# A hybrid decoder layer on eight cores: new recurrent states from ScalarE's copies in the output stage, and 12 identity products at the second norm

## What was changed

The step `states` gets a part for ScalarE, which copies both banks of sums into the new tiles `state_sums`; `new_states` goes from the output stage into the last stage and reads these copies instead of the banks. The third number of `FILLERS` goes from 21 to 12. Besides, several steps change places: the load of the own rows one slab later, the copies of memory keys and of the recurrence's values later on ScalarE, the turned keys of earlier rows (`pre_k`) and the levels, the early square root (`root`, 1), and three more steps in `MOVED`, among them the split of slab 34 (the weights of `up_hg1`), which ScalarE now does right behind the rest of slab 33.

```diff
-FILLERS = [0, 0, 21, 6]
-OWN_AFTER = 1
+FILLERS = [0, 0, 12, 6]
+OWN_AFTER = 2
 AFTER = {
-    "memK": [[("ev", "memK"), ("std", 4, 5), ("stats", "own"), ("inv", 4, 5), ("norm", "own")], [("stats", 0),
+    "memK": [[("std", 4, 5), ("stats", "own"), ("inv", 4, 5), ("norm", "own")], [("stats", 0), ("ev", "memK"),
               ("stats", 1)]],
...
-    "hi": [[], [("kv_prev",), ("pre_v", 0), ("turn", "kv"), ("xT", 1), ("norm", 2), ("ev", "hi")]],
-    "hq": [[("ev", "hq"), ("sw_scores",)], [("sw_norm",), ("xT", 2), ("pre_v", 1)]],
+    "hi": [[], [("kv_prev",), ("pre_v", 0), ("turn", "kv"), ("xT", 1), ("norm", 2)]],
+    "hq": [[("ev", "hq"), ("ev", "hi"), ("sw_scores",)], [("sw_norm",), ("xT", 2), ("pre_v", 1)]],
...
-    "gate_sw1": [[("pre_g", 0), ("pairs", 0), ("ev", "gate_sw0")], [("level", 0), ("pre_f", 1), ("filler", 0)]],
-    "gate_mx0": [[("pairs", 1), ("pre_k", 0), ("pre_g", 1)], [("pre_f", 2), ("pre_k", 1), ("pairs", 2),
-                  ("ev", "gate_sw1"), ("pre_g", 2), ("level", 1), ("level", 2)]],
-    "gate_mx1": [[], [("level", 3), ("pre_f", 3), ("ev", "gate_mx1"), ("ev", "gate_mx0"), ("pre_state", 0),
-                  ("pre_k", 2)]],
+    "gate_sw1": [[("pre_g", 0), ("ev", "gate_sw0"), ("pairs", 0)], [("pre_f", 1), ("filler", 0)]],
+    "gate_mx0": [[("pairs", 1), ("level", 0), ("pre_g", 1)], [("pre_f", 2), ("pairs", 2), ("ev", "gate_sw1"),
+                  ("pre_g", 2), ("pre_k", 0), ("level", 1), ("level", 2)]],
+    "gate_mx1": [[], [("pre_k", 1), ("level", 3), ("pre_f", 3), ("ev", "gate_mx1"), ("ev", "gate_mx0"),
+                  ("pre_state", 0), ("pre_k", 2)]],
...
-    "gate_hg0": [[("hg_out",), ("turn_keys",), ("level", 6)], [("hg_norm",)]],
-    "gate_hg1": [[("turn_hg",)], [("root", 1)]],
-    "up_hg0": [[("ev", "gate_hg0"), ("ev", "up_hg0")]],
+    "gate_hg0": [[("hg_out",), ("turn_keys",), ("level", 6)], [("root", 1), ("hg_norm",)]],
+    "gate_hg1": [[("turn_hg",)], []],
+    "up_hg0": [[("ev", "up_hg0"), ("ev", "gate_hg0")]],
     "up_hg1": [[("mix", 0), ("ev", "up_hg1"), ("states",)]],
-    "o": [[("mix", 1), ("new_states",)], [("ev", "o0")], [], [("ev", "o1"), ("filler", 1), ("ev", "gate_hg1"),
-           ("ev", "o2"), ("filler", 2), ("ln1",), ("rest", 40), ("ln1_end",)]],
+    "o": [[("mix", 1)], [("ev", "o0")], [], [("ev", "o1"), ("filler", 1), ("ev", "gate_hg1"), ("ev", "o2"),
+           ("filler", 2), ("ln1",), ("rest", 40), ("ln1_end",)]],
...
-    "out": [[("root", 2), ("hid", 10)], [], [], [], [], [], [("ev", "out0")], [], [], [("ev", "out1")], [
-             ("ev", "out2")]],
+    "out": [[("root", 2), ("hid", 10)], [], [], [], [], [], [("ev", "out0")], [("new_states",)], [], [
+             ("ev", "out1")], [("ev", "out2")]],
 }
 MOVED = {
     "act": {
+        ("states",): ("mix", 1),
         ("split", 32): ("split", 31),
         ("ev", "gate_hg1"): ("split", 35),
         ("split", 28): ("pre_g", 3),
         ("split", 27): ("ev", "gate_mx0"),
+        ("split", 34): ("rest", 33),
     },
     "dve": {
         ("x0_rows",): ("split", 14),
+        ("rest", 69): ("ev", "out0"),
     },
...
+        ST = [sb(f"state_sums{i}", [P, 4, P], F32, eq0 + 2048 * i) for i in range(2)]
...
+                elif what == "states":
+                    for name, dst in (("state_p", ST[0]), ("state_s", ST[1])):
+                        full(act, name)
+                        free(copy(dst[:], by_head(bank_of(name)[:, :], P)), name)
...
                 elif what == "new_states":
-                    for name, st, t in (("state_p", SP, NP - 1), ("state_s", SS, T - 1)):
-                        full(dve, name)
+                    for name, st, t, add in (("state_p", SP, NP - 1, ST[0]), ("state_s", SS, T - 1, ST[1])):
+                        freed(dve, name)
                         for h in range(4):
                             ins = dve.scalar_tensor_tensor(out=st[:, h, :], in0=st[:, h, :], scalar=F[:, h, t:t + 1],
-                                                           in1=bank_of(name)[:, P * h:P * h + P], op0=ALU.mult, op1=ALU.add)
-                        free(ins, name)
-                        freed(dve, name)
-                        dve.engine_nop().then_inc(S["new_state"], 1)
+                                                           in1=add[:, h, :], op0=ALU.mult, op1=ALU.add)
+                        ins.then_inc(S["new_state"], 1)
```

## The program it belongs to

```python
x = layer_norm(x, ln0_w, ln0_b)
proj = x @ w_in                                   # 1024 -> 6400
sq, sk, sv, hq, hf, hi, hg, mq, gl = jnp.split(proj, IN_OFFSETS, axis=-1)
# (A) sliding-window attention with sinks and ALiBi -> o_sw
# (B) gated recurrence, 4 heads, state 128 x 128 a head
f = lb + (1.0 - lb) * jax.nn.sigmoid(hf)
q_h, k_h, v_h = jax.nn.silu(hq), 1.0 - f, hi
# S_t = diag(f_t) S_{t-1} + k_t v_t^T,  o_t = S_t^T q_t; the last S is an output
o_h, s_fin = hgrn2_chunkwise(q_h, k_h, v_h, jnp.log(f), s0)
o_h = rms_norm(o_h) * hg_norm_w * jax.nn.silu(hg)
# (C) cross-attention over 256 memory tokens -> o_m
g = jax.nn.sigmoid(gl)                            # three gates of 1024
mix = g[0] * (o_sw @ w_up_sw) + g[1] * (o_h @ w_up_hg) + g[2] * (o_m @ w_up_mx)
h = layer_norm(ALPHA * x + mix @ w_o, ln1_w, ln1_b)          # the second norm
ff_gate, ff_up = jnp.split(h @ w_ffn_in, 2, axis=-1)         # D_FF = 2816
y = layer_norm(ALPHA * h + (jax.nn.silu(ff_gate) * ff_up) @ w_ffn_out, ln2_w, ln2_b)
```

## Where the time went without the edit

| | |
|---|---|
| time, median of 3 runs | 330.08 us (329.65 to 330.36) |
| the profiled execution's own time | 330.3 us |
| its span on the slowest core | 328.4 us (cores: 323.5 to 328.4) |
| mean granted TensorE clock, by core | 0.985 to 0.997 |
| busy: TensorE, VectorE, ScalarE, GpSimd | 94%, 76%, 62%, 11% |
| chain that ended last | TensorE 76%, DMA 8%, ScalarE 6%, VectorE 3%, issue 3% |
| TensorE busy, 184 to 199 us | 15.00 of 15.00 us |
| TensorE busy, 199 to 217 us (branch to output products) | 15.74 of 18.00 us |
| TensorE busy, 217 to 231 us (second norm, fillers counted) | 11.66 of 14.00 us |
| TensorE busy, 231 to 304 us (feed-forward) | 73.00 of 73.00 us |
| VectorE busy, 304 to 322 us (last stage) | 12.64 of 18.00 us |

### One profiled run, no edit

The page is one execution under the profiler, slowest core; times in us unless marked ns, Lnnn a source line. Parts: engine busy times, 40 slices in busy tenths (PEclk is TensorE's granted clock), DMA queues, the critical chain, the costliest instruction groups (busy, mean ns, idle before and its releaser), DMA issues.

```text
span 328.4 us, 4434 instructions; the slowest of 8 cores (323.5 to 328.4 us)
## 1 busy us (share of the span) xinstructions
PE 307.6 (94%) x1690; PEld 221.2 (67%) x1690; DVE 249.1 (76%) x279; ACT 203.0 (62%) x262; POOL 37.5 (11%) x57
## 2 busy tenths in 40 slices
PE   8678989999999999999999998897999999999991
PEld 3477857867674678778876665596566666666891
DVE  0465897455795755658888789897999999999955
ACT  1446888686965743544865568652968686889600
POOL 3000001300004000833029100011000000000000
PEclk9999999999999999999999999999999999999997
DMA  6999989495426808954698999885899999999401
GB/s 97 297 347 309 340 252 342 154 301 215 144 114 194 316 35 278 367 209 171 214 347 273 274 336 346 300 290 199 275 311 308 339 335 349 353 343 346 178 2 36
DMA packets 13962, 84.05 MB, mean 256 GB/s; under 512 B 1839, under 2 KB 2461, under 8 KB 4980
## 3 DMA queue, kind: packets, MB, share of 16 engines
q1 hardware_dynamic: 12388, 79.73, 71.7%
q0 software_dynamic: 1120, 2.90, 3.4%
q10 hardware_dynamic: 432, 1.11, 1.4%
HBM read 82.72 MB, written 1.15 MB: 255 GB/s over the span
## 4 chain that ended last, share of the span: by engine, by line
PE 76%; DMA 8%; ACT 6%; DVE 3%; issue 3%; SPq 2%; DVEq 0%; ACTq 0%
PE bank L557 22%; PE bank L559 21%; PE bank L558 21%; DMA w_raw<-in_weights 8%; ACT w_hi L1047 2%; PE bank L670 1%; PE bank L861 1%; PE bank L749 1%; PE bank L649 1%; ACT prev_x L1104 1%; SPq L931 1%; ACT own_x L1104 1%; DVE w_lo L1347 1%; SPq L936 1%; PE bank L891 1%
## 5 line engine op out<-in xcount | busy, mean ns | idle before, releaser
L1347 DVE TENSOR_TENSOR w_lo<-w_raw,w_hi 128x2048 fp32r<-128x2048 f32 (+2 forms) x78 | 164.7, 2137 | 37.7 <-ACT w_hi L1047 36.7
L1047 ACT ACTIVATE w_hi<-w_raw 128x2048 fp32r<-128x2048 f32 (+2 forms) x78 | 136.7, 1779 | 23.2 <-PE bank L559 14.0
L557 PE MATMUL bank<-w_hi,own_lo 128*72 128x512 f32 (+1 forms) x104 | 40.9, 393 | 1.4 <-DVE own_lo L1387 0.9
L559 PE MATMUL bank<-w_hi,own_hi 128*72 128x512 f32 (+1 forms) x104 | 40.1, 385 | 0.0
L558 PE MATMUL bank<-w_lo,own_hi 128*72 128x512 f32 (+1 forms) x104 | 40.0, 385 | 0.0
L557 PE MATMUL bank<-w_hi,h_lo 128*72 128x512 f32 x88 | 35.1, 399 | 2.3 <-issue 1.6
L559 PE MATMUL bank<-w_hi,h_hi 128*72 128x512 f32 x88 | 34.7, 394 | 0.0
L558 PE MATMUL bank<-w_lo,h_hi 128*72 128x512 f32 x88 | 34.7, 394 | 0.0
L557 PEld LDWEIGHTS bank<-w_hi,own_lo 128*72 128x72 f32 x104 | 14.7, 141 | 10.0 <-issue 2.2
L557 PE MATMUL bank<-w_hi,hidden_lo 128*72 128x256 f32 (+1 forms) x66 | 21.0, 319 | 0.0
L559 PE MATMUL bank<-w_hi,hidden_hi 128*72 128x256 f32 (+1 forms) x66 | 21.0, 318 | 0.0
(11 more groups left out here) (297 smaller groups left out, 564.5 us busy)
## 6 DMA issues: line engine op xcount, KB each, us to landing
w_raw<-in_weights SPq DMA_DIRECT2D x70, 1024.0 KB, 8.7
w_raw<-in_weights SPq DMA_DIRECT2D x4, 512.0 KB, 15.4
prev_rows<-in_x_prev SPq DMA_DIRECT2D x3, 512.0 KB, 19.6
mem_raw<-in_mem_T ACTq DMA_DIRECT2D x2, 512.0 KB, 12.6
ln_w_rows<-in_ln_w POOLq DMA_DIRECT2D x3, 288.0 KB, 6.5
ln_b_rows<-in_ln_b POOLq DMA_DIRECT2D x3, 288.0 KB, 7.9
sample_mem_kT<-in_mem_kT_s SPq DMA_DIRECT2D x1, 512.0 KB, 8.0
sample_mem_v<-in_mem_v_s SPq DMA_DIRECT2D x1, 512.0 KB, 10.1
```

The source lines that it names most:

```text
L557: pe.matmul(out, al, bh, start=start, stop=False, skip_group_check=True)
L559: return pe.matmul(out, ah, bh, start=False, stop=stop, skip_group_check=True)
L1047: return act.activation(dst, src, ACT.Copy)
L1347: dve.tensor_tensor(WL[SLOT[u]][:, k, :], RAW[SLOT[u]][:, k, :], f32(WH[HI[u]][:, k, :]), ALU.subtract).then_inc(w_lo, 1)
```

## Forecast, written ahead of the run

Around the change TensorE was taken to bound the kernel, time moving only where it idles or does work feeding nothing. Gains of 1.5 + 1.1 = 2.6 us, about 2.2 kept, gave 327.9 us, between 326.6 and 329.9.

## Timing with the edit

The kernel now needs 0.82% less time.

The changed kernel takes 328.35 us (median of 12 runs) where the kernel before takes 330.38 us in the same comparison; the ratio of the two is 0.9918, 95% interval 0.9891 to 0.9945, or 2.7 us less (330.38 x 0.0082; 1.8 to 3.6 us by the interval). Four of the 12 runs of the changed kernel were slow ones (341.9 to 356.1 us, some cores of one die at a lower clock), which the median holds and every ratio here leaves out. The forecast was 327.9 us, between 326.6 and 329.9.

A forecast was written before the change was run, and what follows sets the result against it.

The forecast's parts named there:

- Nine identity products less: Second norm: with 12 identity products instead of 21, the first quarter of h releases the transposes; about 1.5 us less.
- An earlier weight split on ScalarE: Before the branch copy: one split moved into ScalarE's idle time, table load up to 1.9 us earlier; 1.1 us gained.
- The state updates: Output stage: they leave VectorE, but ScalarE's copies delay its next split as much; nothing. Last stage: fit into idle time.
- The deduction: Taken off the 2.6 us sum, keeping about 2.2, since the norm's VectorE chain may give some back.
- The granted clock, the way to be slower: First feed-forward slabs: fewer identity products idle TensorE, its clock falls for microseconds; about 332 us; slower at all: 0.11.
- The moves at the start: Start of the kernel: counted as nothing, because the chain there waits for the weight transfers.

## Afterwards

### Why the prediction was right, and where it was short

The measured outcome has two causes, in two stages of the kernel. Nine identity products fewer at the second norm shorten the stage from the first state product (the first of those that make the new recurrent states) to the first feed-forward product by 1.59 us. A weight split that ScalarE does earlier shortens the stage before it, from the recurrence's first output product to the first state product, by 1.26 us. Each of these two small edits gives its part by itself. That is 2.85 us by the stages of the traces; the comparison of times gives 2.7 us (1.8 to 3.6). The times alone are less sharp: a kernel with the two edits and nothing else has both stages as short, and took 1.5 us less than before (0.6 to 2.4). So it is in part luck that the time comes within half a microsecond of the forecast.

**Nine identity products less: 1.5 us forecast, 1.54 us measured.** The prediction said that the products held the transposes at the second norm, since VectorE had the first quarter of h ready at 222.79 us and the transposes began at 224.48. With 12 instead of 21 as the only edit, the stage from the first state product to the first feed-forward product fell from 20.89 to 19.35 us, and the transposes' idle time ended with the quarter of h, not with the products. By the stages this is the larger cause. The margin was thinner than forecast: the 12 products were to take 2.7 us and end 0.3 us before the quarter; in the changed kernel they took 2.84 us and ended 0.12 us before it.

**An earlier weight split on ScalarE: 1.1 us forecast, 1.29 us measured.** The prediction read that ScalarE idled 2.92 us before it copied the high part of the recurrence's branch and later loaded a table for a gate whose bank TensorE waited 1.12 us for. With the split of slab 34 moved into the idle time as the only edit, the load came 1.8 us earlier against the recurrence's first output product (1.9 us in the changed kernel), the wait was gone, and the stage fell from 20.39 to 19.10 us. The row of the wait held 1.12 of the 1.29 us; the rest is overlap, since without the wait the next product starts 0.23 us behind the one before it, which lasts 0.40 us, and with it 1.51 us behind. The Trainium skill, ScalarE: Activation LUTs, What ACT_TABLE_LOAD costs, gives 1283 ns for the load and some 1380 ns of draining for a switch of tables. The trace agrees with the first, 1.28 us, and not with the second: the load at 199.12 follows a split that ends at 197.19 + 1.91 = 199.10, and the gate's function starts at 200.41, so the switch cost 1.3 us here.

**The state updates, after which the change is named: nothing forecast, nothing measured.** Moved alone, with ScalarE's copies, they left the stage of the second norm at 20.86 us and the time at 331.68 us against 330.68, ratio 1.0014 (0.9987 to 1.0041). ScalarE's copies take 1.08 us ahead of the split that VectorE needs next, so VectorE waits 2.32 us where it had worked 2.3, and the first quarter of h is ready no earlier, 18.0 us behind the first state product. With 12 identity products the stage is 19.31 us with the updates on VectorE and 19.30 us without. In the last stage the updates fit into VectorE's idle time before the last sum, which shrank from 5.22 to 3.14 us.

**The deduction was the step that failed.** The prediction's sum was 2.6 us, and it kept 2.2 because the norm's VectorE chain might give some back. Nothing came back: the feed-forward stage is 64.6 us and the last one 30.6 us in both kernels, and TensorE is busy without a gap from 231 to 304 us in both (73.00 of 73.00 us). The gain in the two stages was 2.85 us. This rests on the stages; the interval of the times, 1.8 to 3.6 us, holds both 2.2 and 2.6.

**The granted clock, the way to be slower: a real danger, not met, and priced too high.** The forecast was about 332 us if the shorter run of products let the clock fall. With 12 products the granted clock stayed at 1.00 from the norm to the end of the feed-forward (220.4 to 290 us on the slowest core). Without any, TensorE idled 2.86 us before the transposes of h, the clock then stood at 0.60 on the mean of 4 us on the slowest core, most of that time at its lower level, 1.2 GHz, and the feed-forward stage took 1.6 us more on the mean. That is about what the nine products fewer give, 1.54 us, but less than the whole gain, and less than half of the 4.1 us between the forecast and 332: the kernel without identity products is still faster than the one before (ratio 0.9954, 0.9918 to 0.9990). The Trainium skill, TensorE: Matmul & The Clock Gate, in the section "Wait — 56ns, not 53.3ns?", has products of 512 columns 426.7 ns apart while the array is at the lower level; the trace agrees, 0.42 to 0.43 us there (starts at 223.18, 223.61 and 224.03), and 0.23 us at the upper one.

**The moves at the start: counted as nothing, left open.** With 21 products again and the split back in its place, the rest of the change gave 0.9981 (0.9958 to 1.0004), and its trace shows the stages of before. Up to 1.4 us may lie in the first 180 us, where the cores of one profile differ by 3 to 8 us; no run separates it from that scatter. The clock differs from core to core there too: between 112 and 128 us the mean granted clock was 0.89 on two cores in the profile before and on five in that of the changed kernel, and 1.00 on the others. What that costs, no run here shows.

### What to carry to other kernels

Where filler work keeps an engine's clock up, compare its end with the moment at which the next real operand is ready: what reaches beyond that moment costs nearly its full length (here the transposes began 1.69 us behind the operand, and the stage lost 1.54), what ends before it costs nothing and may still be needed. When a wait ends at an engine's late function or table load, look further up in that engine's order for idle time into which one of the tasks ahead of it can move. Work taken off an engine is worth nothing where, as here, that engine's next task then waits as long for the engine that took the work over.

### What was not expected of the hardware

In the kernel without identity products TensorE's clock fell on all eight cores. On the slowest one the engine had been busy 0.57 of the 4.00 us from 218 to 222 us: 2.86 us idle in one piece, then two transposes, 0.57 us idle, and two more. The idle time did not slow the very next work: the first two feed-forward products still started 0.23 to 0.27 us apart, and the slower pace, 0.41 to 0.43 us, began with the third, 1.78 us behind the end of the long idle time. Gaps of 1.1 and 1.6 us between products left the clock at 1.00 in the profiles before and after. VectorE's update of four 128 x 128 tiles took 1.13 us from the copies and 1.12 us from the banks, so the copies made the updates no faster.
